# First 14 slices of each layer: x's two halves side by side in two passes, the low half copied by ScalarE and added by VectorE

**Trace summary.** One profiled execution on the slowest core, in us unless ns is written; L12 is line 12 of the kernel. 1 busy time (PEld: TensorE's weight loads), 2 busy tenths in 40 slices (PEclk: granted clock), 3 DMA queues, 4 the chain that ended last, 5 costly groups with the idle time before them and its releaser, 6 DMA issues.

```text
span 1863.2 us, 35017 instructions
## 1 busy us (share of the span) xinstructions
PE 1816.0 (97%) x11720; PEld 1554.9 (83%) x11720; DVE 1376.3 (74%) x1867; ACT 951.1 (51%) x1128; POOL 547.2 (29%) x632
## 2 busy tenths in 40 slices
PE   5999999999999999999999999999999999999998
PEld 5898888877877898888899888887877778878887
DVE  6986666788787777666678766678787876766657
ACT  5334444656666564334354344446656575633334
POOL 5044444172452010002402433433452700000043
PEclk9999999999999999999999999999999999999999
DMA  7465555666455557665555555556465555566655
GB/s 288 142 207 193 195 179 200 193 204 212 164 206 202 177 177 267 228 229 210 217 189 178 188 194 180 201 206 204 171 209 201 193 186 182 192 247 240 235 203 204
DMA packets 80788, 377.00 MB, mean 202 GB/s; under 512 B 20848, under 2 KB 27536, under 8 KB 41872
## 3 DMA queue, kind: packets, MB, share of 16 engines
q1 hardware_dynamic: 76560, 360.00, 55.7%
q0 software_dynamic: 2368, 10.99, 1.5%
q10 hardware_dynamic: 1760, 4.75, 0.6%
HBM read 356.00 MB, written 21.79 MB: 203 GB/s over the span
## 4 chain that ended last, share of the span: by engine, by line
PE 84%; DVE 7%; issue 4%; DMA 2%; ACT 2%; POOL 1%; SPq 0%; DVEq 0%; ACTq 0%; POOLq 0%
PE mm L1705 21%; PE mm L1752 14%; PE mm L1753 13%; PE mm L1754 13%; PE mm L1709 11%; DVE w_lo L1036 2%; DMA raw<-in_stream 2%; PE mm L1695 1%; PE bs L1874 1%; PE mm L1697 1%; PE mm L1696 1%; PE b L1864 1%; PE bs L1880 1%; ACT w_hi L717 1%; PE b L1931 1%
## 5 line engine op out<-in xcount | busy, mean ns | idle before, releaser
L1036 DVE TENSOR_TENSOR w_lo<-raw,w_hi 128x2048 fp32r<-128x2048 f32 x299 | 697.4, 2337 | 237.0 <-ACT w_hi L717 227.8
L717 ACT ACTIVATE w_hi<-raw 128x2048 fp32r<-128x2048 f32 x299 | 569.9, 1912 | 428.9 <-DMA raw<-in_stream 425.7
L1705 PE MATMUL mm<-h_both,w_hi 128*128 128x512 f32 x1728 | 414.8, 392 | 0.0
L1705 PEld LDWEIGHTS mm<-h_both,w_hi 128*128 128x128 f32 x1728 | 317.4, 188 | 63.5 <-issue 0.3
L1752 PE MATMUL mm<-w_lo,h_both 128*128 128x512 f32 x768 | 306.8, 399 | 2.3 <-ACT gt L854 2.3
L1753 PE MATMUL mm<-w_hi,h_both 128*128 128x512 f32 x768 | 299.6, 390 | 0.0
L1754 PE MATMUL mm<-w_hi,h_both 128*128 128x512 f32 x768 | 299.4, 390 | 0.0
L1709 PEld LDWEIGHTS mm<-h_both,w_lo 128*128 128x128 f32 x1728 | 221.5, 191 | 8.4
L1709 PE MATMUL mm<-h_both,w_lo 128*128 128x256 f32 x1728 | 224.1, 283 | 0.0
L698 POOL TENSOR_TENSOR ssum<-ssum,proj 128x256 f32<-128x256 f32 x32 | 76.5, 2392 | 379.3 <-ACT proj L1005 352.6
L1752 PEld LDWEIGHTS mm<-w_lo,h_both 128*128 128x128 f32 x768 | 144.2, 188 | 37.5 <-ACT gt L854 6.7
(11 more groups left out here) (341 smaller groups left out, 2653.5 us busy)
## 6 DMA issues: line engine op xcount, KB each, us to landing
raw<-in_stream SPq DMA_DIRECT2D x300, 1024.0 KB, 4.9
gscr<-gt SPq DMA_DIRECT2D x48, 256.0 KB, 6.0
gin<-gscr SPq DMA_DIRECT2D x24, 512.0 KB, 5.7
bd<-in_bdense SPq DMA_DIRECT2D x16, 384.0 KB, 5.2
lam<-lscr SPq DMA_DIRECT2D x128, 32.0 KB, 3.4
crow<-cscr POOLq DMA_DIRECT2D x16, 256.0 KB, 5.5
x_old<-out POOLq DMA_DIRECT2D x2, 2048.0 KB, 12.5
out<-proj ACTq DMA_DIRECT2D x8, 512.0 KB, 5.3
```

Of the source, the lines that this page charges most:

```text
L717: e.activation(w_hi[:, j % RAW, :], raw[:, j % RAW, :], ACT.Copy).then_inc(hi_done, 1)
L1036: e.tensor_tensor(w_lo[:, j % RAW, :], raw[:, j % RAW, :], w_hi[:, j % RAW, :].bitcast(F32), ALU.subtract).then_inc(lo_done, 1)
L1705: e.matmul(mm[:, j % 2, :], w_hi[:, j % RAW, k * P:k * P + P], h_both[:, k].rearrange("p a t -> p (a t)"), start=k == 0, stop=False)
```

**Old kernel.**

| what | value |
|---|---|
| median of 3 runs | 1860.54 us (1859.03 to 1862.31) |
| the profiled execution's own time | 1864.92 us |
| its span | 1863.2 us |
| TensorE (PE) busy | 1816.0 us, 97% |
| weight loads (PEld) | 1554.9 us, 83% |
| VectorE (DVE) busy | 1376.3 us, 74% |
| ScalarE (ACT) busy | 951.1 us, 51% |
| GpSimd (POOL) busy | 547.2 us, 29% |
| chain that ended last, share by engine | PE 84%, DVE 7%, issue 4%, DMA 2%, ACT 2% |

**Computes.**

```python
h = rmsnorm(x, norm_w[i])
proj = h @ w_in[i]
(u, s5_gate, z, xbc, dt_raw, q, k, v, att_gate, merge_logits) = jnp.split(proj, pts, axis=-1)
```

**Change tried.** Slices 0 to 5 and 8 to 15 of each layer are done by the two passes, as the second stage is. Slice 0, whose x arrives in quarters, has the 512-column and the 256-column matmul of a block one after the other. Slices 2 and 3 take the whole banks `by` and `bs`. ScalarE's round n gets a `part` right behind its `hi`; VectorE's eviction becomes a `join` and a product by `rstd` in place, in `proj` or `kt`. The counter of joins per layer grows from 40 to 54. Slices 6 and 7 stay as they are.

```diff
-N_JOIN = 40
+N_FIRST, N_JOIN = 14, 54
...
-            def part(n, done, count, half=ta):
+            def part(n, done, count, half=ta, bank=None):
...
-                e.activation(half[:], mm[:, n % 2, 0:256], ACT.Copy).then_inc(lo_part, 1)
+                e.activation(half[:], mm[:, n % 2, 0:256] if bank is None else bank[:, 0:256], ACT.Copy).then_inc(lo_part, 1)
...
+                nj = e.snap(L * N_JOIN + 1)
                 for n in range(16):
                     hi(nb, n + LEAD)
+                    if n not in (6, 7):
+                        part(n, nb[0] + (n + 3), nj + (n if n < 6 else n - 2), bank=(by, bs)[n - 2] if n in (2, 3) else None)
...
-                    bank = (by, bs)[n - 2][:, 0:TOK] if n in (2, 3) else mm[:, n % 2, 0:256]
-                    if n < 4:
-                        LV.mark(tt_(proj[:, BC + n, :], bank, rstd[:], ALU.mult), f"in{n}")
-                    elif n < 6:
-                        LV.mark(tt_(kt[:, n - 4, :], bank, rstd[:], ALU.mult), "k_raw" if n == 5 else "in4")
+                    if n < 6:
+                        to = proj[:, BC + n, :] if n < 4 else kt[:, n - 4, :]
+                        join(to, n, nj + (n + 1), bank=(by, bs)[n - 2] if n in (2, 3) else None)
+                        LV.mark(tt_(to, to, rstd[:], ALU.mult), "k_raw" if n == 5 else f"in{n}")
...
-                    elif 8 <= n < 14:
-                        LV.mark(tt_(by_lag(proj[:, U + n - 8, :]), by_chunk(bank), by_chunk(rstd[:]), ALU.mult), f"in{n}")
-                    elif n >= 14:
-                        tt_(by_lag(proj[:, U + n - 8, :]), by_chunk(bank), by_chunk(rstd[:]), ALU.mult).then_inc(in_read, 1)
+                    elif n >= 8:
+                        to = proj[:, U + n - 8, :]
+                        join(by_lag(to), n, nj + (n - 1), order=by_chunk)
+                        ins = tt_(by_lag(to), by_lag(to), by_chunk(rstd[:]), ALU.mult)
...
+                bank = mm[:, j % 2, :] if out is None else out
                 if both and not before and not after:
                     e.wait_ge(hi_done, nb + (j + 1))
                     for k in range(KT):
-                        e.matmul(mm[:, j % 2, :], w_hi[:, j % RAW, k * P:k * P + P], h_both[:, k].rearrange("p a t -> p (a t)"),
+                        e.matmul(bank, w_hi[:, j % RAW, k * P:k * P + P], h_both[:, k].rearrange("p a t -> p (a t)"),
                                  start=k == 0, stop=False)
                     e.wait_ge(lo_done, nb + (j + 1 + RAW))
...
-                        pair(nb, n, first if n == 0 else None, both=False, out=(by, bs)[n - 2][:, 0:TOK] if n in (2, 3) else None)
+                        pair(nb, n, first if n == 0 else None, out=(by, bs)[n - 2][:] if n in (2, 3) else None)
```

More of the change, by code:

```diff
@@ L828, in _ @@
                     nb = start(L, N_IN, I, 8)
-                    nj = e.snap(L * N_JOIN + I * 8 + 1)
+                    nj = e.snap(L * N_JOIN + I * 8 + (N_FIRST + 1))
                     W.s5(L, I, 0)
@@ L946, in glu_hi @@
                     LA.mark(e.activation(ys[:, SG + 2 * j:SG + 2 * j + 2, :], proj[:, 2 * j:2 * j + 2, :], ACT.Copy), f"glu_hi{j}")
-                nj = e.snap(L * N_JOIN + 33)
+                nj = e.snap(L * N_JOIN + (N_FIRST + 33))
                 for n in range(12):
@@ L1057, in _, with join @@
             S_A = {LV: LA, MV: MA}
-            def join(out, n, count, order=lambda a: a, half=ta):
+            def join(out, n, count, order=lambda a: a, half=ta, bank=None):
                 e.wait_ge(lo_part, count)
                 W.settle()
-                tt_(out, order(half[:]), order(mm[:, n % 2, 256:512]), ALU.add).then_inc(joined, 1)
+                tt_(out, order(half[:]), order(mm[:, n % 2, 256:512] if bank is None else bank[:, 256:512]), ALU.add).then_inc(joined, 1)
                 e.wait_ge(joined, count + 1)
@@ L1240, in _ @@
                 nb = e.snap(L * N_LAYER)
+                nj = e.snap(L * N_JOIN)
                 for n in range(16):
@@ L1259, in _ @@
                         LV.mark(ins, "v_in")
-                    elif 8 <= n < 14:
-                        LV.mark(tt_(by_lag(proj[:, U + n - 8, :]), by_chunk(bank), by_chunk(rstd[:]), ALU.mult), f"in{n}")
-                    elif n >= 14:
-                        tt_(by_lag(proj[:, U + n - 8, :]), by_chunk(bank), by_chunk(rstd[:]), ALU.mult).then_inc(in_read, 1)
+                    elif n >= 8:
+                        to = proj[:, U + n - 8, :]
+                        join(by_lag(to), n, nj + (n - 1), order=by_chunk)
+                        ins = tt_(by_lag(to), by_lag(to), by_chunk(rstd[:]), ALU.mult)
+                        if n < 14:
+                            LV.mark(ins, f"in{n}")
+                        else:
+                            ins.then_inc(in_read, 1)
                     if n == 5:
@@ L1395, in _ @@
                     nb = e.snap(L * N_LAYER + N_IN + I * 8)
-                    nj = e.snap(L * N_JOIN + I * 8)
+                    nj = e.snap(L * N_JOIN + I * 8 + N_FIRST)
                     W.s5(L, I, 0)
@@ L1551, in _ @@
                 nb = e.snap(L * N_LAYER + N_SG)
-                nj = e.snap(L * N_JOIN + 32)
+                nj = e.snap(L * N_JOIN + (N_FIRST + 32))
                 def ssd_lo(q):
@@ L1708, in pair @@
                     for k in range(KT):
-                        ins = e.matmul(mm[:, j % 2, 256:512], w_lo[:, j % RAW, k * P:k * P + P], h_hi[:, k, :], start=False, stop=k == KT - 1)
+                        ins = e.matmul(bank[:, 256:512], w_lo[:, j % RAW, k * P:k * P + P], h_hi[:, k, :], start=False, stop=k == KT - 1)
                     ins.then_inc(pair_done, 1)
@@ L1716, in pair @@
                     w = slice(k * P, k * P + P)
[L1717 to L1720, removed]
                     e.matmul(mm[:, j % 2, :], w_hi[:, j % RAW, w], h_both[:, k].rearrange("p a t -> p (a t)"), start=k == 0, stop=False)
```

**After the run.** Run time went up by 1.1%.

The changed kernel took a median of **1881.1 us** (1880.19 to 1882.52, 4 runs) beside 1861.34 us (1859.03 to 1862.31, 4 runs) of the kernel before on the same chip: ratio 1.0111, 95% interval 1.0098 to 1.0123, so 19.8 us slower. The prediction was 1879.7 us.

A forecast was written before the change was run, and what follows sets the result against it. VectorE's chain was taken to bound the first slices, TensorE the second stage. Joins cost 8.5 us in the first layer, 17.2 in both; the clock adds 2, so 1860.54 + 19.2 = 1879.7 us, range 1868 to 1887.

The forecast's parts named there:

- What bounds the stage: First slices: VectorE's own list sets the stage's end, with two hand-overs; TensorE's shorter slices are lost in longer waits.
- Slice 0, and four joins of 0.57 to `rtok`: VectorE's chain up to `rtok`: slice 0 costs 0 (second layer +0.2), slices 1 to 4 cost 2.3 us.
- TensorE's wait ahead of slice 6, 6.5 us: Before slice 6's transposes TensorE waits for `rtok` about 6.5 us in place of 2.28.
- Slice 8, the copy behind hi of 11: The copy queues behind `hi` of 11, so `lo` of 11 starts at 90.2 against 86.01; total 4.2 us.
- Slices 9 and 10: Slice 9 adds 0.3 us; slice 10's copy, behind the square root and `hi` of 13, adds 1.85; total 6.35.
- Slices 11 to 13: Three joins on VectorE's chain at 0.78 us each add 2.35; total 8.7 us in the first layer.
- Waits ahead of slices 12 and 15, 3 to 5 us: TensorE waits for VectorE 3 to 5 us before each; the wait before 12 costs nothing on the path.
- The clock, +2: Half-clock stretches after TensorE's waits before slices 6 and 15 add 2 us, bounds -3 and +6.
- The rule of the Trainium skill: All four waits before slices 6 and 15 bring half clock: 17.2 + 3.0 = 20.2 in place of 19.2.
- Rival of the root's wait: VectorE's 3.91 us wait before `lo` of 13 absorbs earlier additions: 11.4 us slower, 1872; chance 0.13.
- Rival of TensorE's pace: TensorE sets the pace and joins hide in VectorE's waits: -5.6, some 1855 us; chance 0.07.
- Rival of the clock: The clock falls at every long wait, more than once: 17.2 + 6 = 23.2, 1884 us; chance 0.2.

The follow-up runs named there:

- the second trace of before: The kernel before, unedited, profiled a second time: that execution took 1862.37 us.
- The first half: Two passes and joins in slices 0 to 5 alone, the rest as in the kernel before: 1869.67 us beside 1859.54.
- filled waits: The change plus 44, 28 and 16 unread TensorE products ahead of the `rtok` wait, slice 12 and slice 15 in each layer: 1879.30 us beside 1859.30.
- the kernel with the last eight slices alone: Two passes and joins in slices 8 to 15 alone, the rest as in the kernel before: 1870.88 us, ratio 1.0061.
- the run without joins: The change with only each bank's upper half evicted by one product, no copy or addition: 1860.48 us beside the kernel before's 1859.54.
- the second measurement of the change: The change run again with no edit, on another chip: 1882.31 us beside 1860.54 of the kernel before.

**Why the prediction was right, point by point.**

The time came out as forecast, 19.2 us against 19.8 and 21.8, and by the mechanism named. Where its terms were off, they were off in both directions, so that its closeness is in part luck.

- *What bounds the stage*: right. TensorE's gain without joins is 0.9 us the wrong way, within what can be told; both halves of the joins cost.
- *Slice 0, and four joins of 0.57 to `rtok`*: too small. The chain from the arrival of `par` to `rtok` took 68.56 - 41.77 = 26.79 us against 64.80 - 40.91 = 23.89, so 2.9 and not 2.3: ahead of the sums in slices 1 and 3 VectorE waits 0.18 and 0.38 us that it didn't wait before. The chain's head came 0.86 later too, but that is the arrival of `par`, which differs by executions (VectorE's chain begins at 39.97 in the second trace of before, at 41.22 in that of the change). In the second layer the chain is again 2.9 longer (967.69 to 994.43 against 956.28 to 980.12), and slice 0's join adds 0.8 ahead of it, where 0.2 was taken (0.57 less two shorter slices). This step was mis-sized: 2 x 2.3 + 0.2 = 4.8 us for both layers, up to 2 x 2.9 + 0.8 = 6.6 in the traces. The first half's 10.1 also hold the clock of slice 6 in the second layer, some 2.4 (below); the rest isn't told apart.
- *TensorE's wait ahead of slice 6, 6.5 us*: 8.09 and 5.91 in the two layers, 7.62 and 5.91 in the second trace.
- *Slice 8, the copy behind hi of 11*: +1.9 was the step, to 4.2 in all; `lo` of 11 starts at 91.24, 5.2 late, of which 3.76 stood at `rtok`: +1.5.
- *Slices 9 and 10*: +0.3 and +1.85 were the steps; `lo` of 13 is 7.2 late, so +2.0 for both. The copy behind the root is where it was placed.
- *Slices 11 to 13*: slice 15 starts 133.33 - 124.59 = 8.74 us late, forecast 8.7. That is 1.5 for the three joins in place of 2.35, though their turned product was mis-sized: 0.73 to 0.94 in slices 10 to 12, where 0.62 was taken and 0.71 was the upper bound (in slices 8 and 9, with GpSimd idle, it did take 0.62). GpSimd's work falls on other rows than before (`lo` of 13 took 2.73 us in the earlier trace rows and takes 2.43), which may be what gave the rest back; no run tells. That 8.7 met 8.74 is luck: 1.5 us too little up to `rtok`, 0.86 of them `par`'s arrival in this execution, stood against 1.4 too much behind it.
- *Waits ahead of slices 12 and 15, 3 to 5 us*: 3.90 and 3.83 ahead of 12, 2.58 and 2.24 ahead of 15. The second is below the forecast: the first pass of slice 12 took 5.51 us in place of 3.93, so that TensorE came some 1.6 later to that wait.
- *The clock, +2*: right in size, and the two new stretches are where they were argued. In the first traces slice 15 of the first layer is new at half clock (+1.6, 5.53 for a first pass in place of 3.93), and so is slice 6 of the second (+2.4, 8.3 us in place of 5.85). But slice 15 of the second, which was to stay at half clock, is at full clock where the kernel before had lost 1.5: 2.5 in all. Beside the second trace of before, which has no such stretch, the clock's part is larger by the traces; by the times with filled waits it is 2 or nothing.
- *The rule of the Trainium skill* ("TensorE: Matmul & The Clock Gate", section "HAM oscillation — how this bites in real kernels"), that each burst behind a long wait starts at half clock: the change's waits of 3.8 us and more agree in all eight places of its two traces (3.83 to 8.09 us); 2.58 and 2.71 agree, 2.23 and 2.24 don't, and one of 2.69 in the kernel with the last eight slices alone doesn't either (its first pass took 3.94). By the rule the sum was 20.2, by the trace 19.2; the two measurements lie on either side of 20.
- *Rival of the root's wait*: out, the halves add up. *Rival of TensorE's pace*: out by the run without joins. *Rival of the clock* (1884): its time was not far off, but the loss is still 20.0 us at full clock, so the clock doesn't carry it. Executions of one kernel do differ in it: in the second measurement of the change 1880.94 us at a mean granted clock of 0.991, 1883.51 at 0.989.

**What to carry to other kernels.**

An eviction that becomes copy, sum and product is paid in full where the evicting engine's list has no gap. Where a copy joins another engine's queue, look at what stands ahead of it there: here a square root that itself waited for the chain. A shorter matrix product gains nothing while its engine leaves each wait at the same time as before; take the wait away first, as the version with `hi` of 13 ahead of the root and a filled wait does. No run put the two passes on top of that version, so what they would give there is not shown.

**What the runs showed of the hardware that I had not expected.**

- The same wait may or may not bring TensorE to half clock: 2.26 us ahead of slice 6 left it at 1.00 in the second trace of the kernel before, 2.28 us brought it down in the first. Ten unread products in such a wait were worth 2.1 us in the kernel before.
- Some of VectorE's operations that read two operands from SBUF took longer where GpSimd was busy. The same `lo` took 2.29 us with GpSimd idle and 3.40 with it busy for 3.32 of them (windows of the two instructions in the change; GpSimd's busy time is the figure just ahead of the clock):

```profile
91.24:93.53 2.29, 2.29 (x16) 2.06 (x15) 2.29 (x3) 0.10 (x1) 0.00 (x0) 1.00 0.92 326
118.26:121.66 3.40, 3.33 (x16) 2.64 (x15) 3.40 (x3) 0.00 (x0) 3.32 (x2) 1.00 0.80 287
```

In the same stretch the change's sums, which read one operand from PSUM, kept their time, and its products, which now read both from SBUF, did not (VectorE, slices 11 and 12):

```profile
116.81 0.61 DVE L1043 TENSOR_TENSOR proj<-ta,mm 128x256 f32<-128x256 f32 x1 [0.17 <-DVE kk L1314]
117.57 0.84 DVE L1043 TENSOR_TENSOR proj<-proj,rstd 128x256 f32<-128x256 f32 x1
...
123.07 0.65 DVE L1043 TENSOR_TENSOR proj<-ta,mm 128x256 f32<-128x256 f32 x1 [0.17 <-DVE rotw L1325]
123.86 0.94 DVE L1043 TENSOR_TENSOR proj<-proj,rstd 128x256 f32<-128x256 f32 x1
```

The old product read the bank and took 0.63 at the same place. So the split did not only add an instruction, it also took the old one's operand out of PSUM. Yet not every such overlap costs: in the kernel before, a `lo` at 109.97 took 2.27 us with GpSimd busy for 2.09 of them. The Trainium skill, in "SBUF — State Buffer", section "Who interferes with whom", says that a VectorE instruction with two SBUF inputs contends with a GpSimd instruction that reads SBUF; the rows agree in kind. No run here took GpSimd's work away, so the cause is argued and not shown.
